# Smaller pieces when v is stored, the sample's projections by halves of the tokens, and four smaller moves in a hybrid diffusion layer

## The edit

Six edits, in the order of the program:

1. **v.** `dr.v` gets the other layout. A block is now stored by eight transfers of 32 KB with 256-byte pieces (four issued by ACT, four by SP in a new `store_v`), and read by a single contiguous transfer of 256 KB (the prompt's by POOL, the sample's all by SP). A gelu that reuses a buffer waits for all eight pieces.
2. **Gate bias of the prompt.** The eight additions to `xj` are spread: two after the load of `pb` 2, two after `pb` 3, two after `ada` 9, two after `out` 0, each behind a wait for a step of `mg_step`.
3. **Squares of the prompt.** All 64 on ACT; DVE runs the scan steps 44 to 127 in one piece. `keep` moves to every third iteration.
4. **xf of the prompt.** All eight bias additions stand after the load of `w2` 3, in order of `tb`.
5. **The sample's proj by halves.** `proj_order(1)` does all `m` for the first half of the tokens, then all `m` for the second. All weights of proj and out therefore stay on chip: seven tiles get places of their own (`own_place`) with waits of their own. Behind each of the second half's first four steps, PE does `out` of one token block of the first half; DVE and ACT do J's steps between those of proj. `out` 4 to 7 follow after proj and wait for `mg_step` 32. `J_BEGIN[1]` is now 0 to 3 and 8 to 11.
6. **POOL in the sample.** `add_out` of blocks 0, 1; load of `w1` 0; `add_out` of 2, 3; loads of `w1` 1 to 4; `add_out` of 4 to 7.

The diff, cut to its core:

```diff
-J_BEGIN = (list(range(8)), [0, 1, 2, 3, 6, 7, 8, 9])
+J_BEGIN = (list(range(8)), [0, 1, 2, 3, 8, 9, 10, 11])
+J_MOD = (7, 10)
+OWN_PLACE = [(1, "pb", 2)] + [(1, q, 3) for q in ("ga", "pa", "gb", "pb")] + [(1, "out", 0), (1, "out", 1)]
...
+def proj_order(hf):
+    if hf == 0:
+        return [(m, th) for m in range(8) for th in range(2)]
+    return [(m, th) for th in range(2) for m in range(8)]
...
+        def store_v(hf, gb):
+            for g4 in range(2):
+                e.wait_ge(*free_at("Y", hf, 2 * gb + g4))
+            v = dr.v[hf, gb].rearrange("(g h) j n -> j h g n", h=16)
+            for j in range(4, 8):
+                ld(v[j], Yg[hf][gb % len(Yg[hf])][16 * j:16 * j + 16], v_out[gb % 2])
+
+        def load_v(gb):
+            e.wait_ge(v_out[gb % 2], 128 * (4 + gb // 2 + 1))
+            ld(vT[1][:, gb, :], dr.v[1, gb].rearrange("p j n -> p (j n)"), v_in)
...
                 for gb in range(8):
                     load_y(1, gb)
+                    if gb:
+                        store_v(1, gb - 1)
+                store_v(1, 7)
                 e.wait_ge(w2_tile, 4)
-                for gb in range(0, 8, 2):
-                    load_v(1, gb)
+                for gb in range(8):
+                    load_v(gb)
...
             if i == tile_no[0, "w2", 3]:
-                add_bias(0, xf, gb2, 1, g2_in, 32, xa2_made, 4, 8)
-            if i == tile_no[0, "w2", 4]:
-                add_bias(0, xf, gb2, 1, g2_in, 32, xa2_made, 0, 4)
+                add_bias(0, xf, gb2, 1, g2_in, 32, xa2_made, 0, 8)
...
-            if i == tile_no[0, "pb", 3]:
-                add_bias(0, xj, gb1, 0, gb1_in, 16, xa1_made, 0, 8)
+            for key, steps in (((0, "pb", 2), (4, 5)), ((0, "pb", 3), (8, 9)), (("ada", 9), (11, 12)), ((0, "out", 0), (14, 15))):
+                if i == tile_no[key]:
+                    for step in steps:
+                        e.wait_ge(mg_step, step)
+                        add_bias(0, xj, gb1, 0, gb1_in, 16, xa1_made, row, row + 1)
+                        row += 1
...
                 if tb % 4 == 0:
-                    e.wait_ge(mg_step, 16 * hf + 15 + tb // 4)
+                    e.wait_ge(mg_step, (15 + tb // 4, 24 + 2 * tb)[hf])
...
+            for p, (m, th) in enumerate(proj_order(hf)):
+                ...
+                if hf == 1 and 8 <= p < 12:
+                    out(p - 8)
+            for tb in range(4 * hf, 8):
+                out(tb)
...
                 before = gb - len(Yg[hf])
                 if before >= 0:
-                    e.wait_ge(v_out[before % 2], 16 * (4 * hf + before // 2 + 1))
+                    e.wait_ge(v_out[before % 2], 128 * (4 * hf + before // 2 + 1))
...
-                e.dma_start(out=dr.v[hf, gb], in_=Yt[:]).then_inc(v_out[gb % 2], 16)
+                v = dr.v[hf, gb].rearrange("(g h) j n -> j h g n", h=16)
+                for j in range(4):
+                    e.dma_start(out=v[j], in_=Yt[16 * j:16 * j + 16]).then_inc(v_out[gb % 2], 16)
...
+                if hf == 1 and p >= 9:
+                    j_step(p - 9)          # ACT
...
+                elif p >= 8:
+                    if p == 8:
+                        e.wait_ge(g1_in, 32)
+                    j_step(p - 8)          # DVE
...
-            for it in range(16 * hf, 64):
-                m, th = w1_order(hf)[it]
-                if hf == 1 or it % 4 == 3:
-                    ...
-                if hf == 0:
-                    scan_steps(44 + it, 45 + it)
+            if hf == 0:
+                scan_steps(44, 128)
```

More of the change, by code:

```diff
@@ L17 @@
 ZB = 4
-NWSEM = 13
+NWSEM = 21
 Y_AT = 5
@@ L246, in bank_order @@
         use("glu", hf, 0, 16)
-        for w in range(4):
-            use("proj", hf, 16 * w, 16 * w + 16)
-            if hf == 0:
-                use("ada2", 0, 2 + w, 3 + w)
-        use("out", hf, 0, 16)
+        for p in range(16):
+            use("proj", hf, 4 * p, 4 * p + 4)
+            if hf == 0 and p % 4 == 3:
+                use("ada2", 0, 2 + p // 4, 3 + p // 4)
+            if hf == 1 and 8 <= p < 12:
+                use("out", 1, 2 * (p - 8), 2 * (p - 8) + 2)
+        use("out", hf, 8 * hf, 16)
         if hf == 0:
@@ L732, in pool @@
         load_to(tile_no["ada", 6] + 1)
-        for gb in range(1, 8, 2):
-            load_v(0, gb)
+        for gb in range(8):
+            load_v(gb)
         def add_bias(hf, xs, gb, second, g_sem, g_count, done, lo, hi):
@@ L1388, in act, with j_step @@
                     sd("F", 0, 4 + (2, 4, 7, 10).index(it))
[L1389 to L1404 removed]
+            begin, lag = J_BEGIN[hf], J_LAG[hf]
+            def j_step(s):
                 if s - lag in begin:
@@ L1417, in act @@
                         pooling(1)
-                if hf == 1 and 8 <= s < 12:
-                    for it in range(4 * s - 32, 4 * s - 28):
+                if hf == 1 and J_MOD[1] < s <= J_MOD[1] + 4:
+                    for it in range(4 * (s - J_MOD[1]) - 4, 4 * (s - J_MOD[1])):
                         w1(1, it)
@@ L1422, in act @@
                 keep(("J", s))
+            for p in range(16):
+                m = proj_order(hf)[p][0]
+                b = got("proj", hf, 4 * p)
+                if p:
+                    e.wait_ge(*free_at("proj", hf, 4 * p - 3))
+                else:
+                    e.wait_ge(vg_made, 16 * hf + 16)
+                evicted(e.activation(out=sig[hf][0][:], in_=b[:], func=AF.Sigmoid, bias=binT[:, 12 + m:13 + m], scale=1.0), "proj", hf, 4 * p)
+                b = got("proj", hf, 4 * p + 2)
+                if p:
+                    e.wait_ge(*free_at("proj", hf, 4 * p - 1))
+                evicted(e.activation(out=sig[hf][1][:], in_=b[:], func=AF.Sigmoid, bias=binT[:, 20 + m:21 + m], scale=1.0), "proj", hf, 4 * p + 2)
+                keep(("proj", p))
+                if hf == 1 and p >= 9:
+                    j_step(p - 9)
+            for s in range(7 * hf, begin[7] + lag + 4):
+                j_step(s)
             modulated("J", hf, 1, h2T[hf], sc2p, sh2)
@@ L1441, in act @@
                 sd("F", 0, 3)
-                e.wait_ge(w2_tile, 4)
-                for gb in range(1, 8, 2):
-                    load_v(1, gb)
             else:
```

211 lines of the change are left out of this document (106 added, 105 removed), and 3 rows, old and new, of the table KEEP_AT.

## The computation

```
def token_mixer(h, s0_f, s0_b, grid_w, lp):
    z = h @ lp['w_in'] + lp['b_in']          # u_a, u_b, g_a, g_b
    ...
    y_f, sf = s5_direction(u_a, s0_f, ..., reverse=False)
    y_b, sb = s5_direction(u_a, s0_b, ..., reverse=True)
    v = jax.nn.gelu(y_f + y_b)
    v = v * jax.nn.sigmoid(v @ lp['w_glu'] + lp['b_glu'])
    ya = v @ lp['w_proj_a']
    yb = pool_mix(u_b, ...) @ lp['w_proj_b']
    merged = jax.nn.sigmoid(g_a) * ya + jax.nn.sigmoid(g_b) * yb
    return merged @ lp['w_out'] + lp['b_out'], sf, sb

def trunk_layer(x, mod, ...):
    h = layer_norm(x) * (1.0 + mod[:, 1]) + mod[:, 0]
    tm, sf, sb = token_mixer(h, ...)
    x = layer_norm(DEEPNORM_ALPHA * x + mod[:, 2] * tm, lp['ln1_g'], lp['ln1_b'])
    h2 = layer_norm(x) * (1.0 + mod[:, 4]) + mod[:, 3]
    f = jnp.square(jax.nn.relu(h2 @ lp['w_mlp1'] + lp['b_mlp1'])) @ lp['w_mlp2'] + lp['b_mlp2']
    x = layer_norm(DEEPNORM_ALPHA * x + mod[:, 5] * f, lp['ln2_g'], lp['ln2_b'])
```

## Where the time went without the edit

| | us |
|---|---|
| median of three executions | 1393.39 |
| the profiled execution | 1389.55 |
| its span on core 2 | 1388.5 |
| PE busy | 1046.6 (75%) |
| DVE busy | 795.7 (57%) |
| ACT busy | 489.4 (35%) |
| POOL busy | 310.3 (22%) |

### One profiled run, no edit

How to read it: one execution, slowest core, us unless ns; L and a number is a source line. 1 busy time by engine, 2 the same in 40 slices (tenths; PEclk the granted TensorE clock), 3 DMA queues, 4 the chain that set the end, 5 groups by cost and what they waited for, 6 DMA issues and landing times.

```text
span 1388.5 us, 20453 instructions; the slowest of 8 cores (1370.8 to 1388.5 us)
## 1 busy us (share of the span) xinstructions
PE 1046.6 (75%) x6581; PEld 546.1 (39%) x6666; DVE 795.7 (57%) x1468; ACT 489.4 (35%) x693; POOL 310.3 (22%) x332
## 2 busy tenths in 40 slices
PE   0377358567799697659994979808999768999994
PEld 0354244255544243344441435403443334444442
DVE  7894677730466969846778411517237873452266
ACT  4365476252432121267762101106121157330000
POOL 2553746903101500000022000100005320022000
PEclk9999579755699899779997999958999979999997
DMA  9846664899685468546433373894743523753415
GB/s 206 177 124 187 144 143 114 192 204 262 174 171 91 81 118 206 137 118 167 86 67 107 83 183 114 161 271 92 161 90 64 122 88 132 129 88 107 91 31 91
DMA packets 87656, 186.50 MB, mean 134 GB/s; under 512 B 44224, under 2 KB 50176, under 8 KB 79104
## 3 DMA queue, kind: packets, MB, share of 16 engines
q0 software_dynamic: 16320, 77.38, 32.3%
q1 hardware_dynamic: 57376, 91.11, 22.9%
q10 hardware_dynamic: 13856, 16.72, 3.6%
HBM read 219.29 MB, written 40.08 MB: 187 GB/s over the span
## 4 chain that ended last, share of the span: by engine, by line
PE 51%; DVE 20%; DMA 10%; issue 9%; ACT 4%; ACTq 3%; SPq 2%; DVEq 1%; POOLq 0%
PE psum L808 28%; PE psum L1099 8%; PE psum L1088 4%; DMA s5wS<-u 3%; PE psum L1019 3%; ACTq L1212 2%; DMA s5wP<-u 2%; PE psum L802 2%; DVE T1S L1710 2%; DMA Cm<-cmat 2%; SPq L475 2%; DMA vT<-v 1%; DVE psum L1656 1%; DVE xj L1499 1%; DVE T1P L1653 1%
## 5 line engine op out<-in xcount | busy, mean ns | idle before, releaser
L808 PE MATMUL psum<-h2T,wring 128*128 128x512 bf16 x1002 | 219.8, 379 | 4.5 <-ACT h2T L1137 3.5
L1099 PE MATMUL psum<-wring,hid 128*128 128x512 bf16 x750 | 171.5, 389 | 22.8 <-DVE hid L1821 20.8
L808 PEld LDWEIGHTS psum<-h2T,wring 128*128 128x128 bf16 x1024 | 100.1, 98 | 123.6 <-issue 3.4
L1099 PEld LDWEIGHTS psum<-wring,hid 128*128 128x128 bf16 x768 | 75.9, 100 | 115.9 <-issue 30.9
L1372 ACT ACTIVATE rl<-psum,bias 128x512 f32<-128x512 f32 x128 | 87.2, 684 | 83.1 <-PE psum L808 77.7
L1837 DVE TENSOR_TENSOR rl<-psum,gate 128x512 f32<-128x512 f32 x32 | 22.1, 691 | 148.2 <-PE psum L1099 127.4
L1821 DVE TENSOR_TENSOR hid<-rl 128x512 bf16<-128x512 f32 x64 | 63.9, 1008 | 73.5 <-ACT rl L1372 73.5
L666 POOL DMA_DIRECT2D wring<-w x32 | 17.1, 535 | 396.2 <-PE psum L808 253.5
L808 PE MATMUL psum<-hTP,wring 128*128 128x512 bf16 x368 | 92.6, 397 | 7.5 <-ACT ZS L1119 2.9
L1019 PE MATMUL psum<-vT,wring 128*128 128x512 bf16 x256 | 58.5, 393 | 36.9 <-DMA vT<-v 36.9
L808 PE MATMUL psum<-hTr,wring 128*128 128x512 bf16 x251 | 62.7, 392 | 5.8 <-issue 5.6
(11 more groups left out here) (212 smaller groups left out, 2005.0 us busy)
## 6 DMA issues: line engine op xcount, KB each, us to landing
wring<-w POOLq DMA_DIRECT2D x32, 1024.0 KB, 9.1
wring<-w_ada POOLq DMA_DIRECT2D x12, 1024.0 KB, 16.3
xsl<-xin SPq DMA_DIRECT2D x16, 512.0 KB, 9.6
xj<-xin SPq DMA_DIRECT2D x128, 64.0 KB, 4.1
x1s<-xj SPq DMA_DIRECT2D x16, 512.0 KB, 2.8
xf<-x1s SPq DMA_DIRECT2D x16, 512.0 KB, 9.3
yout<-xf SPq DMA_DIRECT2D x128, 64.0 KB, 2.0
wy<-WYb ACTq DMA_DIRECT2D x16, 256.0 KB, 3.7
```

What stands on the lines that cost most here:

```text
L808: t = e.matmul(b[:], lhsT=wv[:, k, cols], rhs=rhs[:, k, ts], start=(k == 0), stop=(k == nk - 1))
L1099: t = e.matmul(b[:], lhsT=hid[:, 8 * ks + k, tb * 128:(tb + 1) * 128], rhs=wv[:, k, :], start=(ks == 0 and k == 0), stop=(ks == 3 and k == 7))
```

## Measured

New time over old: 0.9536, so faster.

The changed kernel takes 1326.85 us (median of four executions, 1320.81 to 1337.36) against 1393.29 (median of four of the kernel before): a ratio of 0.9536, 95% interval 0.9471 to 0.9601. The forecast was 1323. Ratios here compare undisturbed executions on one chip only; medians of a few executions may contain a disturbed one.

What follows compares the result with a forecast made beforehand. PE, busy 75% of the span, was taken as the bound, with its long waits the target. 34.5 + 14.9 + 2.7 + 18.7 = 70.8 off 1389.55 gave 1318.8, on the median's scale 1323, range 1312 to 1336.

Steps and rivals of the forecast that it cites:

- v and glu: From the end of the prompt's w2 to the sample's proj: 73.2 us becomes 38.7, 34.5 gained (30 to 37).
- 0 to 1 us of wait remains: Sample's glu: v is there at 894.7 to 900.5, a 256 KB transfer taking 9.3 us, so PE hardly waits.
- The limit that I named second: At the sample's glu: DVE ends the prompt's last affine at 906.7, some 1 us after glu's first bank would be done.
- Squares and scan: Prompt's w1 to w2: without DVE's squares ACT just keeps up, PE's 18.4 us standstill shrinks; 14.9 gained (10 to 16).
- Gate bias: Prompt's proj and `out`: 10.9 us wait goes, 8 us wait for `out`'s second weight comes; 2.7 gained (-4 to 10.9).
- the 10.9: Prompt's proj: PE's 10.9 us wait for DVE, held beside POOL's bias additions, goes when these are spread in pairs.
- The sample's second half: Sample's proj to unbroken w1: 197.2 us becomes 178.5, 18.7 gained; 29 without waits, 5 if DVE and ACT later by 14.
- DVE 7.5 us late at `mg_step` 32: Sample's proj, second half: DVE finishes `mg_step` 32 late by 7.5 us, and `out` 4 waits for it.
- The first (DVE or ACT the bound): Sample's second half: DVE or ACT becomes bound; 18.7 gain lost gives 1342, DVE held by POOL 1328 to 1332; chance 18%.
- The second's far end: Both Y stages: stores in small pieces hold gelu; a landing of 16 us costs 83 us, so 1406; chance 5%.
- The third rival: Prompt's `out` and sample's second half: weight in time, DVE not late, 8.2 + 10.5 us more, 1304; chance 14%.
- The fourth (v's reads 15 us late): Sample's glu: eight reads on SP stand behind stores and w2's fourth tile; 15 us late gives 1338; chance 5%.

Runs made afterwards that it cites:

- the run with the late bias: Changed kernel, but POOL adds the sample's gate bias to xj 4 to 7 only after add_out 0 to 3 and the w1 loads: 1328.41 us, 0.9541.
- Two later runs: Against the changed kernel: prompt's last two gate-bias additions behind `out`'s second weight, 1319.80 us; no DVE or ACT J step in last three sample proj steps, 1321.59 us.

## Review

### Why the prediction was right, and where its steps missed

**v and glu** (34.5 forecast): 73.2 us became 41.9, 31.3 gained; 32.0 on the mean. The mechanism was right: no issue on ACT, eight reads on SP. The step that missed is "0 to 1 us of wait remains": 6.7, and 8.0 on the mean. The 9.3 us that I put for the read was the landing of a store of the prompt's Y. Here the last read takes 17.4 us from its issue, 871.0, to glu's start at 888.39. The rows of before show as much: the last small read was issued at 883.05 + 35.80 = 918.85, and glu started at 936.68, 17.8 us later. So only the issue went from the wait; the way from the last issue to arrival stayed. The limit that I named second, DVE's last affine, wasn't binding for that reason; glu's own time, 35.2 for 36.3, was right.

**Squares and scan** (14.9): 3.21 left of 18.33, so 15.1 gained on the slowest cores and 11.7 on the mean, as the wait before was 15.2 on the mean; the run that undoes edit 3 costs 12.3 us (0.0088 of 1393). The amount was right, `keep` included. ACT's rows in w1, with 64 squares and 21 copies:

```profile
L1403 ACT ACTIVATE hid<-rl 128x512 bf16<-128x512 f32 x64 | 39.8, 622 | 0.0
L1167 ACT ACTIVATE ZS<-RS 128x512 bf16<-128x512 f32 x21 | 23.0, 1094 | 0.0
```

They never idle for the scan, and w1 takes the same 110.45 us.

The cause was right only in part, and the amount owes something to luck. I took the squares to be late behind scan steps, from the 22.1 us of the 16 squares. In the kernel before, in order of time on core 2, POOL's additions to `xf` stand beside the squares that take long:

```profile
716.81 9.27 POOL L740 TENSOR_TENSOR xf<-xf,gb 128x1024 f32<-128x1024 f32 x4
717.04 9.60 DVE L1821 TENSOR_TENSOR hid<-rl 128x512 bf16<-128x512 f32 x1 [0.78 <-ACT rl L1372]
...
744.58 2.82 DVE L1821 TENSOR_TENSOR hid<-rl 128x512 bf16<-128x512 f32 x1
```

The squares just before these take 0.69 us each and are in time. From 717 on, one square of 9.60, the last of 2.82 and some scan operations of 2.25 to 2.42 us, all beside POOL's additions, take 17.2 us more than such operations do alone; the wait was 18.33. So the 22.1 us already held this. The step that failed is the one that charged the wait to the squares alone and put the eight `xf` additions at nothing: in their old place they are what stretched DVE's work. Edits 3 and 4 together get the scan and these additions apart. Edit 4 without edit 3 is the run with squares on DVE: there the later additions still meet the scan, and all of the gain is lost. Edit 3 without edit 4 was not run, so whether it would do alone stays open.

**Gate bias** (2.7): the wait that I said would come, 8 us for `out`'s second weight, is there with 8.30 us. The stretch gained 4.9, and J 2.1 more. The mis-sized term is the 10.9: proj alone became 15.2 us shorter (115.2 on core 2 before, 100.0 on core 6 after). Behind the wait of before PE ran at a granted clock of 0.50, the lower of its two levels (1.2 GHz), from 470 to 475 us, and of 0.66 from 475 to 480, and that time went with the wait. `out` became 10.3 us longer (27.8 to 38.0), by the 8.30 and by a clock of 0.54 in the 4 us behind that wait (512.77 to 516.77). The total can't tell this edit from nothing. The same happens behind the other waits: the clock is 0.50 for 3.9 us behind the 11.4 us at `out` 4 (1048.10 to 1052.00).

**The sample's second half** (18.7): 184.4 us in place of the 178.5 summed, so 12.8 gained (14.1 on the mean). The mis-sized terms: DVE 7.5 us late at `mg_step` 32, measured 11.4 (10.3 on the mean); proj to its end 110.6, measured 113.2; and `out` 4 to 7, 13.8, measured 15.9, the first 3.9 us of it at the lower clock behind that wait. DVE's late steps were named as the cause and were it. What the sum didn't see is how J's first block waits for `xj`: y's stores, `xj`'s loads, eight bias additions, `add_out`, and so 12.7 us of DVE's idle time early in that half. By the run with the late bias that idle time is worth about 1 us at `out` 4. Edit 6 was never undone by itself.

**The rivals.** The first (DVE or ACT the bound) holds in a part, with DVE. Its mechanism, DVE held by POOL's additions, cost 4 us in the run with the late bias, shows in the changed kernel too (a product of 2.04 us in place of 0.69 at 989.60), and cost most where I had not looked for it, at the prompt's w2. By the Trainium skill, "SBUF — State Buffer", Who interferes with whom, the second to come waits for a whole instruction. The affines of 3.24 and 3.30 us agree: each is some 2 us longer than alone, and one POOL addition takes 2.35 to 2.69 us. The 18.81 us of the earlier trace rows stand beside eight such additions in a row, not one.

The second's far end fell, and a mild form of it is there: the 3 us in the prompt's Y. Landings in the changed kernel (KB each, median us to landing), to be set beside the earlier trace rows, are

```profile
v<-YgP ACTq DMA_DIRECT2D x32, 32.0 KB, 5.4
v<-YgP SPq DMA_DIRECT2D x32, 32.0 KB, 4.6
v<-YgS ACTq DMA_DIRECT2D x32, 32.0 KB, 5.6
```

These are landings of single pieces of 32 KB, eight of which make up the block that the earlier trace rows shows with 9.3 us as one store, so they can't be set against it as they stand. What gelu waits for is the last of the eight. The Trainium skill, "DMA: Bandwidth & Descriptors", Specifications, wants at least 512 bytes for full rate. Here pieces of 256 bytes cost 3 us or so in the prompt's Y, and no run shows a price beyond that.

The third rival (all waits go) did not come: the 8.30 us for `out`'s weight and the 11.4 us for DVE both stood. Two later runs took away the first and most of the second, and gained 6.0 and 2.2 us in their places. The fourth (v's reads 15 us late) came in half: v was late by 8.

The forecast lies 3.9 us under the median, and that closeness is partly luck. Between the profiled executions 61.3 us were gained (1389.55 to 1328.27) against 70.8 forecast, 9.5 short: v gave 3.2 less than its term, the second half 5.9 less, and the gate bias about 2 more. The medians hide over half of that: the profiled execution of before lay 3.84 us under its median, which I added, and that of the changed kernel lies 1.42 us above its own.
